# Norm roots of layer 2 made inside layer 1's last FFN block, 32 gate and up tiles of layer 2 kept in bf16, and a new order in the first stage

## What was changed

Four things. (1) The mean squares and roots of the first three blocks for layer 2's mixer norm are made by a new stream, `next_norm_stream`, woven into the gate and up steps of layer 1's last FFN block; they lie in a tile that outlives the stage (`C.rs1`), and `qk_stream` makes only the fourth itself. VectorE there starts with two norms and makes the angles and masks after them, and the first weight load is issued ahead of GpSimd's waits. (2) Tiles 0 to 31 of layer 2's 44 gate and up tiles are copied once from HBM to HBM as bf16, in 8 copies of 4 tiles issued by GpSimd in the convolution stage, and layer 2's FFN loads these copies. (3) In the first stage the norms, powers, S5 weights and row sums come in another order on each engine. (4) Some tiles share memory (`c1`, `c2`, `acc`, `ti`, the attention's `sq`).

```diff
@@ -464,15 +467,10 @@
         do(v.tensor_tensor(t1[:], t1[:], t2[:], ALU.subtract))
         do(v.tensor_tensor(kim[:], t1[:], den[:], ALU.mult))
         do(v.tensor_copy(P[:, :, :, 0], A1[:]))
-        v.wait_ge(*ident_in.at(0))
-        v.tensor_copy(C.identb[:], C.identf[:]).then_inc(*ident_made.inc())
-        v.wait_ge(*g0_in.at(0))
-        norm(0)
         for n in (1, 2, 4):
             a = (P[:, 0, :, 0:n], P[:, 1, :, 0:n])
             b = tuple(P[:, i, :, n - 1:n].to_broadcast([128, 16, n]) for i in range(2))
             times((P[:, 0, :, n:2 * n], P[:, 1, :, n:2 * n]), a, b, c1[:, :, 0:n], c2[:, :, 0:n])
-        norm(1)
         for e in range(7):
             ins = v.tensor_copy(PR[:, :, :, e], P[:, :, :, 6 - e])
         do(ins)
@@ -480,22 +478,25 @@
         kk = tuple(k_[:, :].unsqueeze(2).to_broadcast([128, 16, 16]) for k_ in (kre, kim))
         times((Bb[:, 0], Bb[:, 1]), (bb[:, 0], bb[:, 1]), kk, c1[:], c2[:])
         weights_b(0, 0)
+        v.wait_ge(*g0_in.at(0))
+        norm(0)
         weights_b(0, 1)
+        norm(1)
         weights_b(0, 2)
-        norm(2)
+        v.wait_ge(*ident_in.at(0))
+        v.tensor_copy(C.identb[:], C.identf[:]).then_inc(*ident_made.inc())
         weights_b(1, 0)
         weights_b(1, 1)
+        norm(2)
         weights_b(1, 2)
         mark["wr"] = dstep.now()
         v.wait_ge(*c_in.at(0))
         do(v.tensor_copy(ccb[:, 0], cc[:, 0]))
         do(v.tensor_scalar(ccb[:, 1], cc[:, 1], -1.0, None, ALU.mult))
         mark["cb"] = dstep.now()
-        norm(3)
         v.wait_ge(*a_exp.at(0))
         v.tensor_scalar(negA[:], negA[:], -1.0, None, ALU.mult).then_inc(*a_neg.inc())
-        v.wait_ge(*const_in.at(2))
-        v.tensor_scalar(C.negm[:], C.trif[:], -1.0, 1e30, ALU.add, ALU.mult)
+        norm(3)
         v.wait_ge(*d_in.at(1))
         put_z(0)
         put_t(0)
...
@@ -535,7 +538,7 @@
         ins.then_inc(*wd_out.inc())
         v.wait_ge(*gb_in.at(0))
         v.tensor_scalar(T["gb"][:], T["gb"][:], 0.5, None, ALU.mult).then_inc(*wd_out.inc())
-        rows(3)
+        weights_c(1)
 
     def pool():
 
@@ -620,17 +623,18 @@
         square(1)
         s.wait_ge(*alog_in.at(0))
         s.activation(negA[:], negA[:], AF.Exp).then_inc(*a_exp.inc())
+        root(1)
         out(0)
-        root(1)
-        for n in range(1, 4):
-            out(n)
+        out(1)
         square(2)
+        out(2)
         root(2)
+        out(3)
         out(4)
+        square(3)
         out(5)
-        square(3)
+        root(3)
         out(6)
-        root(3)
         out(7)
         dt = dtda[:, :, 0:16]
         s.wait_ge(*dt_added.at(0))
...
@@ -941,6 +947,9 @@
                 ins.then_inc(*halo.inc())
                 g.wait_ge(*halo.at(it))
                 g.tensor_copy(hal[:, it % 4, :], xr[it % 3][:, 512:515]).then_inc(*halo_kept.inc())
+                if it % 6 == 2:
+                    u = it // 6 * 4
+                    g.dma_start(out=C.w1_gu[u:u + 4], in_=I["p_gu"][1][u:u + 4]).then_inc(*C.w1_copied.inc())
                 if it == 15:
                     g.dma_start(out=ring[1], in_=wslice(Win, 2560, 512)).then_inc(*ring_in[1].inc())
             if at(step - 1, "z") == 15:
@@ -1286,7 +1295,7 @@
 
     def load(n):
         kind, b, i = unit_at[n]
-        src, k = {"out": (Wo, nh), "gu": (Wg, 8), "dn": (Wd, 11)}[kind]
+        src, k = {"out": (Wo, nh), "gu": (C.w1_gu if layer and i < 32 else Wg, 8), "dn": (Wd, 11)}[kind]
         if n >= R:
             g.wait_ge(*f_mm.at(n - R))
         g.dma_start(out=ring[n % R][:, 0:k, :].rearrange("p k f -> p (k f)"), in_=src[i]).then_inc(*w_in[n % R].inc())
...
@@ -1777,8 +1786,58 @@
     ffn_ = f_stream(C, 0, 12, "p_out0", mix_k, mix_ready, mix_load, f_buffers(C), C.psums("f_ps", 3, [128, 512], F32),
                     lambda: None, lambda b: nc.vector.wait_ge(*h_in[b].at(0)), {0, 1, 2})
     plan = plan_of((NT + 2) * 10, [(4 * b + 5) * 10 + 5 for b in range(NB)], {0, 1, 2})
-    weave(C, [mix, ffn_], plan)
+    last = sum(len(row) for row in f_order({0, 1, 2})[0][:NB - 1])
+    after = [last + 25 + n * 38 // 26 for n in range(26)] + [last + 68]
+    weave(C, [mix, ffn_, next_norm_stream(C)], beside(plan, after))
     C.release(m)
+
+
+def next_norm_stream(C):
+
+    nc, hT = C.nc, C.hT
+    s, t_ = nc.scalar, nc.tensor
+    sq = C.sc[:].rearrange("p h l -> p (h l)").rearrange("p (k t) -> p k t", k=4)
+    sums = [C.R3[b][:] for b in range(3)]
+    squared, summed, logged = C.events("e_squared", "e_summed", "e_logged")
+    LAG = 2
+
+    def steps():
+        for n in range(24 + LAG):
+            yield "sq", n
+        yield "root", 0
+
+    def act():
+        s.wait_ge(*C.y_out.at(NT - 1))
+        for kind, n in steps():
+            if kind == "sq" and n < 24:
+                b, k = n // KT, n % KT
+                s.wait_ge(*C.h_done("dn", b, k))
+                if n >= 4:
+                    s.wait_ge(*summed.at(n - 4))
+                s.activation(sq[:, n % 4, :], hT[:, k, b * 512:(b + 1) * 512], AF.Square).then_inc(*squared.inc())
+            if kind == "root":
+                for b in range(3):
+                    s.wait_ge(*summed.at(b * KT + KT - 1))
+                    s.activation(C.rs1[:, b, :], sums[b], AF.Ln, bias=EPS, scale=1.0 / D).then_inc(*logged.inc())
+                s.wait_ge(*logged.at(2))
+                s.activation(C.rs1[:], C.rs1[:], AF.Exp, scale=-0.5)
+            yield
+
+    def pe():
+        t_.wait_ge(*C.y_out.at(NT - 1))
+        for kind, n in steps():
+            if kind == "sq" and n >= LAG:
+                m = n - LAG
+                b, k = m // KT, m % KT
+                t_.wait_ge(*squared.at(m))
+                t_.matmul(sums[b], C.onesb[:], sq[:, m % 4, :], start=(k == 0), stop=(k == KT - 1)).then_inc(*summed.inc())
+            yield
+
+    def idle():
+        for _ in steps():
+            yield
+
+    return {"pe": pe, "act": act, "dve": idle, "pool": idle, "sp": idle}
 
 
 def layer1_mixer(C):
...
@@ -1986,12 +2044,10 @@
 
     def pe():
         for kind, x in steps():
-            if kind == "norm" and x < 4:
-                t_.wait_ge(*squared.at(x))
-                if x > 0:
-                    t_.wait_ge(*logged.at(x - 1))
+            if kind == "norm" and x == 0:
+                t_.wait_ge(*squared.at(0))
                 for k in range(KT):
-                    ins = t_.matmul(X0[:], C.onesb[:], sq[x % 2][:, k, :], start=(k == 0), stop=(k == KT - 1))
+                    ins = t_.matmul(X0[:], C.onesb[:], sq[:, k, :], start=(k == 0), stop=(k == KT - 1))
                 ins.then_inc(*summed.inc())
             if kind == "ret":
                 n = x
...
@@ -2059,6 +2115,7 @@
             yield
 
     def act():
+        s.activation(sq, hT[:, :, 3 * 512:4 * 512], AF.Square).then_inc(*squared.inc())
         s.wait_ge(*const_in.at(3))
         s.activation(invf[:], dmod[:], AF.Exp, scale=-math.log(10000.0) / 64.0).then_inc(*freq.inc())
         for h in range(4):
@@ -2083,22 +2140,14 @@
                 ins.then_inc(*k_copied.inc())
 
         for kind, x in steps():
-            if kind == "norm":
-                if x < 4:
-                    if x >= 2:
-                        s.wait_ge(*summed.at(x - 2))
-                    s.activation(sq[x % 2][:], hT[:, :, x * 512:(x + 1) * 512], AF.Square).then_inc(*squared.inc())
-                b = x - 1
-                if b >= 0:
-                    s.wait_ge(*summed.at(b))
-                    if b >= 2:
-                        s.wait_ge(*normed.at(b - 2))
-                    s.activation(rs[b % 2][:], X0[:], AF.Ln, bias=EPS, scale=1.0 / D).then_inc(*logged.inc())
-                    s.wait_ge(*logged.at(b))
-                    s.activation(rs[b % 2][:], rs[b % 2][:], AF.Exp, scale=-0.5).then_inc(*rooted.inc())
-                if x == 0:
-                    s.wait_ge(*dstep.at(9))
-                    s.activation(trig[:], rr[:], AF.Sin).then_inc(*sined.inc())
+            if kind == "norm" and x == 1:
+                s.wait_ge(*summed.at(0))
+                s.wait_ge(*normed.at(0))
+                s.activation(rs[3], X0[:], AF.Ln, bias=EPS, scale=1.0 / D).then_inc(*logged.inc())
+                s.wait_ge(*logged.at(0))
+                s.activation(rs[3], rs[3], AF.Exp, scale=-0.5).then_inc(*rooted.inc())
+                s.wait_ge(*dstep.at(9))
+                s.activation(trig[:], rr[:], AF.Sin).then_inc(*sined.inc())
             if kind == "ret":
                 n = x - 2
                 if n >= 8:
@@ -2134,16 +2183,28 @@
     def dve():
         serial(v, gate_set, v.memset(keep[:], 1.0))
         v.memset(keep[:, :].rearrange("p (c t) -> p c t", c=4)[:, :, 0:1], 0.0).then_inc(*gate_set.inc())
-        v.wait_ge(*const_in.at(3))
-        v.wait_ge(*freq.at(0))
-        serial(v, dstep, v.tensor_scalar(ang[:, 0, :], pos[:], invf[:, 0:1], None, ALU.mult))
-        serial(v, dstep, v.tensor_scalar(ang[:, 1, :], ang[:, 0, :], math.pi / 2, None, ALU.add))
```

(97 more changed lines are left out.)

## The computation

```python
h = x
for layer in range(2):
    hn = rmsnorm(h, norm_mix_g[layer])
    if layer == 0:   # S5 state space (first 512 columns) beside Mamba-2 SSD with a depthwise conv of width 4
        mix = concat([s5_mixer(u), ssd_mixer(z, silu(conv(xbc)), dt)]) @ ev_out_w[0]
    else:            # retention with rotary q, k beside gated linear attention
        mix = concat([retention_mixer(...), gla_mixer(...)]) @ od_out_w[0]
    h = h + mix
    hn = rmsnorm(h, norm_ffn_g[layer])
    h = h + (silu(hn @ w_gate[layer]) * (hn @ w_up[layer])) @ w_down[layer]
return rmsnorm(h, final_norm_g)
```

## The kernel as it stood

| | before |
|---|---|
| time, median of 3 runs | 2332.23 us (2329.25 to 2334.48) |
| the profiled execution: time | 2337.73 us |
| the profiled execution: span of the slowest core (5) | 2336.2 us |
| spans of the 8 cores | 2308.2 to 2336.2 us |
| PE, DVE, ACT, POOL busy | 86%, 49%, 35%, 30% |
| mean granted TensorE clock of the cores | 0.922 to 0.930 |

### One profiled run, no edit

How to read it: one execution, slowest core, us unless ns; L and a number is a source line. 1 busy time by engine, 2 the same in 40 slices (tenths; PEclk the granted TensorE clock), 3 DMA queues, 4 the chain that set the end, 5 groups by cost and what they waited for, 6 DMA issues and landing times.

```text
span 2336.2 us, 35409 instructions; the slowest of 8 cores (2308.2 to 2336.2 us)
## 1 busy us (share of the span) xinstructions
PE 2008.5 (86%) x11428; PEld 937.6 (40%) x11428; DVE 1151.8 (49%) x1685; ACT 820.6 (35%) x1228; POOL 699.7 (30%) x1021
## 2 busy tenths in 40 slices
PE   4677688359999999999779999798988997999997
PEld 1444444123444444444334443344444453444333
DVE  5768786666546546422264333243544453453332
ACT  3145557224515516221231344343331331332411
POOL 5001011354444434323104200122443452453221
PEclk8689899559999999999879999899999998999999
DMA  6422212448999999999643642556898997998796
GB/s 163 63 46 51 45 49 90 111 107 139 151 173 159 152 169 157 140 136 152 111 90 96 142 106 79 134 147 148 140 166 159 169 179 145 167 164 139 116 212 147
DMA packets 239953, 304.11 MB, mean 130 GB/s; under 512 B 79952, under 2 KB 143504, under 8 KB 238112
## 3 DMA queue, kind: packets, MB, share of 16 engines
q0 software_dynamic: 97136, 188.33, 52.3%
q1 hardware_dynamic: 142640, 113.53, 16.8%
HBM read 438.02 MB, written 52.04 MB: 210 GB/s over the span
## 4 chain that ended last, share of the span: by engine, by line
PE 69%; DVE 12%; DMA 6%; issue 5%; ACT 4%; SPq 3%; POOL 1%; DVEq 0%; ACTq 0%; POOLq 0%; PEldq 0%
PE f_ps L1365 12%; PE l_ps L1365 10%; PE l_ps L1867 7%; PE f_ps L1320 7%; PE l_ps L1320 7%; PE l_ps L1342 5%; PE f_ps L1342 4%; DMA a_V<-d_V 2%; PE px L850 2%; PE l_x L2008 2%; SPq L2345 2%; DVE acc L922 2%; PE l_x L2047 1%; DMA l_region<-p_gu 1%; PE l_x L2053 1%
## 5 line engine op out<-in xcount | busy, mean ns | idle before, releaser
L1365 PE MATMUL l_ps<-l_region 128*128 128x512 bf16 x1408 | 330.3, 387 | 13.4 <-DVE l_region L1444 7.5
L1365 PE MATMUL f_ps<-f_hn,f_w 128*128 128x512 bf16 x1408 | 320.6, 382 | 7.4 <-DVE f_aT L1421 4.4
L1867 PE MATMUL l_ps<-l_region 128*128 128x512 bf16 x1024 | 240.9, 388 | 8.0 <-SPq L162 3.4
L1365 PEld LDWEIGHTS l_ps<-l_region 128*128 128x128 bf16 x1408 | 136.7, 99 | 179.5 <-issue 37.6
L1365 PEld LDWEIGHTS f_ps<-f_hn,f_w 128*128 128x128 bf16 x1408 | 134.8, 98 | 176.2 <-issue 22.4
L1292 POOL DMA_DIRECT2D l_region<-p_gu x176 | 94.8, 539 | 230.5 <-PE l_ps L1365 175.0
L1320 PE MATMUL l_ps<-l_region 128*128 128x512 bf16 x704 | 156.9, 379 | 0.0
L1320 PE MATMUL f_ps<-f_aT,f_w 128*128 128x512 bf16 x704 | 155.6, 379 | 0.0
L1292 POOL DMA_DIRECT2D f_w<-p_gu x176 | 94.7, 540 | 194.5 <-PE f_ps L1365 152.0
L1867 PEld LDWEIGHTS l_ps<-l_region 128*128 128x128 bf16 x1024 | 100.1, 100 | 122.9 <-issue 21.1
L1878 ACT ACTIVATE l_region<-l_ps 128x512 bf16<-128x512 f32 x128 | 76.0, 597 | 201.6 <-PE l_ps L1867 191.2
(11 more groups left out here) (372 smaller groups left out, 3351.7 us busy)
## 6 DMA issues: line engine op xcount, KB each, us to landing
f_w<-p_gu POOLq DMA_DIRECT2D x176, 256.0 KB, 5.9
l_region<-p_gu POOLq DMA_DIRECT2D x176, 256.0 KB, 8.5
f_w<-p_dn POOLq DMA_DIRECT2D x64, 352.0 KB, 9.8
l_region<-p_dn POOLq DMA_DIRECT2D x64, 352.0 KB, 9.4
l_region<-p_out POOLq DMA_DIRECT2D x64, 256.0 KB, 5.6
f_w<-p_out POOLq DMA_DIRECT2D x64, 192.0 KB, 5.1
l_region<-p_vg POOLq DMA_DIRECT2D x9, 1024.0 KB, 10.4
hT<-p_xT SPq DMA_DIRECT2D x4, 2048.0 KB, 20.4
```

What stands on the lines that cost most here:

```text
L1365: ins = t_.matmul(ps[i % 3][:], w[:, k, :], hn[:, k, :], start=(k == 0), stop=(k == KT - 1))
L1867: ins = nc.tensor.matmul(C.P3[n % 3][:], hnT[:, k, t * 128:(t + 1) * 128], w_ring[i % 3][:, k, :], start=(k == 0), stop=(k == KT - 1))
```

## A guess before measuring

TensorE, busy for 86% of the span, was taken as the bound, so gains come only where it stands still. Terms -27 - 9 - 15 + 3 = -48 us gave 2284 us, range 2264 to 2310 in 8 of 10 cases.

## Timing with the edit

Run time went down by 1.2%.

| | before | changed |
|---|---|---|
| median | 2334.17 us (5 runs; with the first 3 alone 2332.23) | 2304.72 us (5 runs) |
| ratio | | 0.9879, 95% interval 0.986 to 0.9898 |
| profiled execution: time | 2337.73 us | 2302.59 us |
| profiled execution: span of the slowest core | 2336.2 us (core 5) | 2301.1 us (core 0) |
| spans of the 8 cores | 2308.2 to 2336.2 us | 2276.1 to 2301.1 us |

What follows compares the result with a forecast made beforehand.

Steps and rivals of the forecast that it cites:

- waits for V: Layer 2's FFN: of the 28.7 us that TensorE waits for V, perhaps 8 us go.
- the start of layer 2: Where layer 2 begins: first projection near 1160 us, rotary ones near 1197 instead of 1229, held by weight loads and tables; 32 us won.
- The 24 added ones-matmuls: In a block that TensorE fills: 24 new ones-matmuls at 0.22 us each, 5 us paid.
- The first stage: VectorE's wait for the identity until 28.3 us is filled by the powers; the stage ends some 9 us sooner.
- The last block's late weights: Layer 2's last FFN block: 7 us lost to late weights before the down matmuls should go.
- The copies' own cost in the convolution stage: Convolution stage: DMA is mostly idle there, issues on GpSimd delay the halo copies a little; 3 us paid.
- the DMA time saved over the whole span: Some 100 us less DMA time in layer 2's FFN without the cast; some 54 us spent on copies in the convolution stage.

## Afterwards

### Why the prediction was right in direction and 20 us too low

The kernel went from 2334.2 to 2304.7 us (ratio 0.9879). The forecast was 2284 us, with 2264 to 2310 as its range: the direction held, and of the places that were to gain all did but one, the waits for V; the likeliest value promised 48 us where some 28 came.

**Main cause of the outcome.** TensorE no longer waits for norm work where layer 2 begins. From layer 1's last down matmul to the first rotary matmul it took 67.9 us, and 50.2 us with three of four roots made earlier (mean of 8 cores); with the three roots, VectorE's order and the first weight load there put back, and all else as in the changed kernel, it took 67.7 us. The place of the load alone gave nothing (51.2 us); roots and VectorE's order are not told apart. The early roots' own matmuls lengthened layer 1's FFN, where TensorE was full, by 5.9 us, and it was short again with the roots put back (627.8 us against 633.9). Net 12 us in the traces, 7.5 us in the mean span. To this the first stage's order adds 7 us at the stage's end, and the bf16 copies add 8 us in layer 2's last block. On one chip the copies alone won 8.8 us of 27.8 (2325.81 us against 2334.61 before and 2306.79 with everything).

**The step that failed: the start of layer 2, sized at 32 us, measured at 17.7.** The prediction took the chain's rotary piece at 1229 us for the first rotary matmul. The chain lists the pieces through which it passes, not first ones. The line's own view in the kernel before, slowest core, last columns first and last start, says:

```profile
L2008 PE MATMUL l_x<-l_region,wqk x256: 376/379/379, 1216.1 to 1310.9; 128*128 128x512 bf16 x128
```

Two groups of 16 such matmuls had run before the one the chain names, at 1216.1 and 1221.3 us, without waiting for VectorE; the one it names is the third, and that one waited 1.1 us for VectorE. The forecast of the start after, 1197 us, was good: the first rotary matmul came at 1200.2 on core 0 and 1193.2 in the mean. Against 1216.1 or, in the mean of cores, 1212.5 us, the same forecast would have said some 16 to 19 us. This one misreading is 13 to 14 of the missing 20 us.

That 1197 us fits is in part luck. The prediction had the rotary matmuls held by weight loads and tables. In the changed kernel TensorE waited 2.6 us a core for weights at the start of layer 2, not at all for tables, and 9.8 us for ScalarE, which empties the projections' banks. ScalarE in turn waited 16.9 us a core (14.5 to 19.4) for stores of V to land. Slowest core, 1140 to 1205 us:

```profile
ACT l_region L1937 <- DMA d_V<-l_region: 17.9, 3, 10.0
```

On that core the first stores of V, 128 KB each, were issued at 1170.7 and 1171.2 us and landed 12.6 and 17.9 us later, at a DMA share of 1.02 to 1.03, beside four weight loads of 1 MB issued from 1164 to 1166 us. In the kernel before, the first such store took 11.6 us on its slowest core, and on no core did ScalarE wait for one there, while TensorE still waited for roots. So with the roots gone these stores are the largest wait left at this place; what it would give to move the loads away from them was not tried.

**The second missed term: waits for V, sized at 8 us, measured at about 1.** In the first three FFN blocks of layer 2 TensorE's waits for the attention's V were 6.9 us a core before and 6.2 after; the whole stretch got 2.9 us shorter. The 8 us were taken off 28.7 us of waits on one core, the slowest. Of these, 10.4 us are the attention's first V, ahead of the FFN blocks, which every core has and which copied weights can't shorten, and the other 18.3 us stand against 6.9 in the mean of the cores. Why the rest stayed is in the trace of the changed kernel. SyncE's issues on core 0 (start, duration):

```profile
1876.06 0.37 SPq L2408 DMA_DIRECT2D a_Q<-d_QsT  x1
1876.47 1.03 SPq L2409 DMA_DIRECT2D a_K<-d_KsT  x1
1877.54 10.96 SPq L2410 DMA_DIRECT2D a_Ks<-d_Kst  x1
1888.54 0.64 SPq L2411 DMA_DIRECT2D a_V<-d_V  x1
```

and the windows around them:

```profile
1860.00:1870.00 10.00, 10.00 (x58) 4.93 (x56) 7.16 (x14) 3.67 (x5) 3.92 (x7) 1.00 0.48 122
1870.00:1880.00 10.00, 10.00 (x60) 5.39 (x59) 5.34 (x9) 3.66 (x6) 6.57 (x9) 1.00 0.54 88
1880.00:1890.00 10.00, 10.00 (x55) 5.01 (x54) 5.97 (x8) 2.43 (x6) 5.85 (x8) 1.00 0.99 160
1890.00:1900.00 10.00, 9.11 (x51) 4.37 (x48) 5.84 (x12) 4.43 (x6) 2.77 (x6) 1.00 1.02 220
1900.00:1910.00 10.00, 0.00 (x0) 0.00 (x0) 1.48 (x2) 0.00 (x0) 5.50 (x5) 0.66 1.07 194
```

While copied tiles are loaded, the last of them issued at 1864 us, the DMA share is about 0.5. The twelve tiles left in float32 are issued from 1866 to 1889 us and the down tiles behind them; the share goes to 1.0, an issue of SyncE takes 10.96 us, V lands 21.9 us after its own issue, and TensorE stands for 11.6 us. It is the same in all these waits: in each of the 7 before and each of the 4 after, the issue of `a_Ks` ahead of V took 9.2 to 15.1 us, beside float32 gate and up tiles, after the change always with down tiles too. The copies took the load off in the stretches between, and left these. Which cores are hit changes from trace to trace of the same kernel (cores 0, 3, 4 and 7 in one, 1, 5 and 6 in the other), and in the first of them the four that are hit have the four longest spans (2295.6 to 2301.1 us against 2276.1 to 2284.7). That more copied tiles would remove these waits was not tried.

**The terms that held, and one that did not.** The 24 added ones-matmuls (they sum the squares over the channels): 5 us said, 5.9 measured. The first stage: 9 said, 7.1 measured; putting its old order back brought the first convolution matmul from 135.0 to 142.2 us. The last block's late weights: 7 said, 7.8 measured. The copies' own cost in the convolution stage did not show: 3 said, nothing measured (374.5 us to 374.1). And the DMA time saved over the whole span was 55 us where 100 less 54 had been worked out. Summed with the two corrected terms, -7 + 6 - 18 - 3 - 8 is -30 us, against -31.0 in the mean of the cores and about -28 in the time of the slowest.

**A suspicion that fell.** The first weight load was also moved ahead of the constants, which then landed 10.0 us after issue in place of 1.9 and held ScalarE for 7.8 us (slowest core), which empties the projections' banks. With only this load put back behind them the start of layer 2 took 51.2 us against 50.2, and the mean span was 32.9 us below the kernel before against 32.0: no loss and no gain. ScalarE then still waited 15.0 us a core for the stores of V, and TensorE waited 7.5 us for weights in place of 2.6 and 6.9 us for ScalarE in place of 9.8. The Trainium skill, page "DMA: Bandwidth & Descriptors", section "Issuing engines are not separate DMA queues", says that transfers of all issuing engines run on the same 16 DMA engines and interleave there. By that rule small loads of SyncE slow down beside GpSimd's large one, and the trace agrees: 64 KB took 10.0 us beside it and 2.4 us without.

**What stays open.** Taken out of the changed kernel, the copies cost more than they win alone: mean span 15.2 us less won (16.8 in place of 32.0) against 8.1 won alone. The rest is in V waits, which rose to 18.8 us a core (one trace) without the copies, though before, also without copies, they were 6.9: 14 waits in place of 7, each again behind a slow issue of `a_Ks`. Every core has some, 5.8 to 31.8 us. That the shifted start changed which loads meet is a guess, and no run settles it. How much of the first stage's 7 us reaches the time of the slowest core is not settled either: with the old order the ratio, 0.9865, has an interval of 0.983 to 0.99, and the mean span lost 2.6 us.

### What to carry to other kernels

Size an idle stretch by the first start of a line's instructions on every core, not by the piece that the chain of waits happens to name; here two groups of matmuls had run ahead of it. Norm sums that the next stage needs are worth moving into a block where TensorE is full when, as here, they cost 6 us there and shorten by 18 us the stretch where it waits in turn with ScalarE and VectorE. A copy of weights that saves a cast paid here where transfers ended last, in the last block, and next to nothing where the DMA engines had room: look at the DMA share window by window. To keep the cheap tiles for the windows at 1.0 is the next thing to try; no run here did.

### What the hardware showed beside this

- A load of 256 KB of float32 cast to bf16 landed 8.1 us after issue, and the same tile as bf16 in 3.7 us. The casting queue before moved 188.33 MB in 52.3% of 2336.2 us, 154 GB/s of what it writes.
- Eight copies of 4 tiles from HBM to HBM with a cast, 8.4 MB written a core, cost the convolution stage nothing that can be read (374.5 to 374.1 us), though the casting queue's share on core 0 went from 7.1% to 27.4% of the 290 us from 130 to 420 us, some 59 us of the 16 engines.
- With the DMA engines full, the issue itself can block: SyncE took up to 15.1 us for one issue of the load `a_Ks` beside the casting loads (the 16 issues on core 0 of the changed kernel: shortest 0.6, median 2.9, longest 15.1 us; the three above 5 us fell in windows with a DMA share of 0.99 to 1.04), and what SyncE issues after it is late by as much.
- The same eight ones-matmuls took 3.57 us, 0.45 us each, where layer 2 begins in the kernel before, at a granted clock of 0.50 (1.2 GHz) from 1160 to 1170 us and with TensorE standing still before them, and 0.22 us each in the full block at a granted clock of 1.00 (2.4 GHz). So the 24 moved ones cost 10.7 us in their old place and 5.3 in the new one.
